# A decoder layer on eight cores: groups of 512 tokens, and the up projection by seven block products

## The diff under test

Cores 4 to 7 get a program of their own. All 1024 tokens go through the first feed-forward as two groups of 512 (t = 0 holds the own block). The gate and up tiles of a hidden block and the 512 tokens are taken as 2x2 blocks each (512 rows of weights by gate or up, 512 rows of x by 256 tokens), and their product is made with seven block products in place of eight (Winograd's form): four sums of weight blocks on GpSimd, four of token blocks, each of the seven products 4 x 3 matmuls of 256 columns, and sums of the results on VectorE and in PSUM. The low parts of products 5 and 6 are made by GpSimd, those of 0 to 4 by VectorE. Down products have 512 columns. The sums of the group norms are made by GpSimd and go through one matmul each, and the first group's norm runs beside the second group's feed-forward. The own projections come after the feed-forwards, as plain float32 products. Cores 0 to 3 keep the program of before with group A of one earlier block and the own (264 columns) and B of two blocks (256 columns). The core of the diff:

```diff
 NEW = SAMPLES * DQ
 NQ = P + NEW
-NEAR = 2
+NEAR = 1
 TA = NEAR * P + NQ
 OWN = NEAR * P
-FAR = NB - NEAR - 1
+NEAR_KEYS = (NEAR + 1) * P
+FAR = 2
 TB = FAR * P
-CH = TB // 2
+CH = TB
+V_PARTS = 5
+GROUP = 512
 H, HD = 16, 64
 F = 2816
...
+            def sum_weights(pool, J):
+                s2, a11, a12, a21, a22, s1, s4 = (raw_unit(J, pos) for pos in range(7))
+                gate_landed(pool, J)
+                up_landed(pool, J)
+                if J >= 2:
+                    pool.wait_ge(L["up_used"], 7 * (J - 2) + 5)
+                pool.tensor_tensor(s1, a21, a22, ALU.add).then_inc(L["w_sum"], 1)
+                pool.wait_ge(L["w_sum"], 4 * J + 1)
+                pool.tensor_tensor(s2, s1, a11, ALU.subtract).then_inc(L["w_sum"], 1)
+                pool.tensor_tensor(a21, a11, a21, ALU.subtract).then_inc(L["w_sum"], 1)
+                if J >= 2:
+                    pool.wait_ge(L["up_used"], 7 * (J - 1))
+                pool.wait_ge(L["w_sum"], 4 * J + 2)
+                pool.tensor_tensor(s4, a12, s2, ALU.subtract).then_inc(L["w_sum"], 1)
...
+            def low_weights(eng, J, p):
+                eng.wait_ge(L["w_high"], 7 * J + p + 1)
+                if p in (0, 1, 4):
+                    eng.wait_ge(L["w_sum"], 4 * J + {0: 3, 1: 4, 4: 4}[p])
+                elif p in (3, 5):
+                    eng.wait_ge(L["w_sum"], 4 * J + {3: 2, 5: 1}[p])
+                eng.tensor_tensor(low_unit(J, UNIT_OF[p]), raw_unit(J, UNIT_OF[p]), high_unit(J, UNIT_OF[p]).bitcast(F32), ALU.subtract) \
+                    .then_inc(L["w_low" if p < 5 else "w_low_pool"], 1)
...
+            def product_region(J, p):
+                x = X_BANK[J % 2]
+                bank, cols = {0: (x, T1), 1: (x, T0), 2: (x + 1, T0), 3: (x + 2, T0), 4: (x, T1), 5: (x + 1, T0), 6: (x + 2, T0)}[p]
+                return ps[:, bank, cols]
+            def up_pe(pe, J):
+                t, j = divmod(J, FT)
+                for p in range(7):
+                    if p == 0 and J >= 2:
+                        pe.wait_ge(L["silu"], 2 * (J - 2) + 1)
+                        pe.wait_ge(L["comb"], 5 * (J - 2) + 1)
+                    elif p == 2 and J >= 2:
+                        pe.wait_ge(L["comb"], 5 * (J - 2) + 4)
+                    elif p == 3 and J >= 2:
+                        pe.wait_ge(L["comb"], 5 * (J - 1))
+                    elif p == 4:
+                        pe.wait_ge(L["comb"], 5 * J + 1)
+                    elif p == 5:
+                        pe.wait_ge(L["comb"], 5 * J + 2)
+                    elif p == 6:
+                        pe.wait_ge(L["comb"], 5 * J + 3)
+                    if p < 5:
+                        pe.wait_ge(L["w_low"], 5 * J + p + 1)
+                    else:
+                        pe.wait_ge(L["w_low_pool"], 2 * J + p - 4)
+                    for kb in range(4):
+                        if j == 0 and kb % 2 == 0:
+                            pe.wait_ge(L["x_lo"], 14 * t + 2 * p + kb // 2 + 1)
+                        rows = slice(kb * P, (kb + 1) * P)
+                        for k, (w, x) in enumerate(((high_unit, xop_high), (high_unit, xop_low), (low_unit, xop_high))):
+                            mm = pe.matmul(product_region(J, p), w(J, UNIT_OF[p])[:, rows], x[:, p, kb, :],
+                                           start=(p in (0, 2, 3) and kb == 0 and k == 0), stop=(kb == 3 and k == 2), skip_group_check=True)
+                    mm.then_inc(L["up_used"], 1)
+            def down_pe(pe, G):
+                t, g = divmod(G, FG)
+                pe.wait_ge(L["d_low"], 2 * G + 2)
+                pe.wait_ge(L["hid_lo"], FT * t + 2 * g + 2)
+                for d in range(KB):
+                    if KB * G + d >= 2:
+                        pe.wait_ge(L["acc"], KB * G + d - 1)
+                    if (G, d) == (FG + 1, 0):
+                        pe.wait_ge(L["l_moved"], 1)
+                    elif (G, d) == (FG + 3, 0):
+                        pe.wait_ge(L["l_log"], 1)
+                    for k in range(2):
+                        for i, (w, x) in enumerate(((dhigh, gh), (dhigh, gl), (dlow, gh))):
+                            mm = pe.matmul(ps[:, 6 + d % 2, :], w[:, k, d * P:(d + 1) * P], x[:, hid_slot(FT * t + 2 * g + k), :],
+                                           start=(k == 0 and i == 0), stop=(k == 1 and i == 2))
+                    mm.then_inc(L["down_out"], 1)
...
+            def combine(dve, J, step):
+                x = X_BANK[J % 2]
+                if step == 0:
+                    dve.wait_ge(L["up_used"], 7 * J + 2)
+                    if J:
+                        dve.wait_ge(L["comb"], 5 * J)
+                    dve.tensor_reduce(u2[:, :], ps[:, x, :].rearrange("p (h n) -> p n h", h=2), mybir.AxisListType.X, ALU.add) \
+                        .then_inc(L["comb"], 1)
+                elif step == 1:
+                    dve.wait_ge(L["up_used"], 7 * J + 3)
+                    dve.wait_ge(L["comb"], 5 * J + 1)
+                    dve.tensor_tensor(u3[:, :], u2[:, :], ps[:, x + 1, T0], ALU.add).then_inc(L["comb"], 1)
+                elif step == 2:
+                    dve.wait_ge(L["up_used"], 7 * J + 4)
+                    dve.wait_ge(L["comb"], 5 * J + 2)
+                    if J:
+                        dve.wait_ge(L["h_done"], 2 * J)
+                    dve.tensor_tensor(c22[:, :], u3[:, :], ps[:, x + 2, T0], ALU.add).then_inc(L["comb"], 1)
+                elif step == 3:
+                    dve.wait_ge(L["up_used"], 7 * J + 6)
+                    dve.tensor_tensor(c21[:, :], u2[:, :], ps[:, x + 1, T0], ALU.add).then_inc(L["comb"], 1)
+                else:
+                    dve.wait_ge(L["up_used"], 7 * J + 7)
+                    if J:
+                        dve.wait_ge(L["silu"], 2 * J)
+                    dve.tensor_tensor(c12[:, :], u2[:, :], ps[:, x + 2, T0], ALU.add).then_inc(L["comb"], 1)
+            def silu_act(act, J, k):
+                if J >= 2:
+                    act.wait_ge(L["h_done"], 2 * (J - 2) + k + 1)
+                if k == 0:
+                    act.wait_ge(L["up_used"], 7 * J + 5)
+                    act.activation(gated[:, J % 2, T0], ps[:, X_BANK[J % 2], T1], ACT.Silu).then_inc(L["silu"], 1)
+                else:
+                    act.wait_ge(L["comb"], 5 * J + 5)
+                    act.activation(gated[:, J % 2, T1], c12[:, :], ACT.Silu).then_inc(L["silu"], 1)
+            def hidden(dve, J, k):
+                dve.wait_ge(L["silu"], 2 * J + k + 1)
+                dve.wait_ge(L["comb"], 5 * J + (4 if k == 0 else 3))
+                if J >= 2 and k == 0:
+                    dve.wait_ge(L["hid_hi"], J - 1)
+                    dve.wait_ge(L["hid_lo"], J - 1)
+                cols = (T0, T1)[k]
+                dve.scalar_tensor_tensor(out=hid[:, J % 2, cols], in0=gated[:, J % 2, cols], scalar=0.5,
+                                         in1=(c21, c22)[k][:, :], op0=ALU.mult, op1=ALU.mult).then_inc(L["h_done"], 1)
+            def hidden_high(act, J):
+                act.wait_ge(L["h_done"], 2 * J + 2)
+                if J >= 4:
+                    act.wait_ge(L["down_out"], hid_used_by(J - 4))
+                act.copy(gh[:, hid_slot(J), :], hid[:, J % 2, :]).then_inc(L["hid_hi"], 1)
+            def hidden_low(dve, J):
+                dve.wait_ge(L["hid_hi"], J + 1)
+                dve.wait_ge(L["h_done"], 2 * J + 2)
+                dve.tensor_tensor(gl[:, hid_slot(J), :], hid[:, J % 2, :], gh[:, hid_slot(J), :].bitcast(F32), ALU.subtract) \
+                    .then_inc(L["hid_lo"], 1)
+            def add_down(dve, G, d):
+                t, g = divmod(G, FG)
+                dve.wait_ge(L["down_out"], KB * G + d + 1)
+                if g == 0:
+                    dve.wait_ge(L["x_scaled"], KB * t + d + 1)
+                else:
+                    dve.wait_ge(L["acc"], KB * (G - 1) + d + 1)
+                dve.tensor_tensor(acc(t)[:, d, :], acc(t)[:, d, :], ps[:, 6 + d % 2, :], ALU.add).then_inc(L["acc"], 1)
...
+            def norm_mean(pe, t, bank):
+                pe.wait_ge(L["l_sum"], (KB - 1) * (t + 1))
+                pe.wait_ge(L["const_in"], 16 * len(SHARED_CONSTS))
+                pe.matmul(ps[:, bank, :], avg[:, :], lns[:, :], start=True, stop=True).then_inc(L["l_mean"], 1)
...
+            def forward_pe(pe):
+                for t in range(2):
+                    up_pe(pe, FT * t)
+                    for g in range(FG):
+                        G = FG * t + g
+                        up_pe(pe, FT * t + 2 * g + 1)
+                        if 2 * g + 2 < FT:
+                            up_pe(pe, FT * t + 2 * g + 2)
+                        down_pe(pe, G)
+                        if G == FG:
+                            pe.wait_ge(L["acc"], KB * (G + 1))
+                            norm_mean(pe, 0, 6)
+                        elif G == FG + 2:
+                            pe.wait_ge(L["acc"], KB * (G + 1))
```

(147 more changed lines are left out.)

1248 lines of the change are left out of this document (1142 added, 106 removed).

## The program it belongs to

```python
x = layer_norm(ALPHA * x + 0.5 * swiglu_half(x, w_ff1_up, w_ff1_down), ln1_g, ln1_b)
q, k, v, conv_in, gates = split(x @ w_in)
o_a = stick_breaking(q, k_all, v_all, ...)        # a query sees all earlier keys
y_b = conv_module(conv_in)                        # GLU, causal depthwise conv of 31 taps, LN, silu, w_proj_b
mix = (sigmoid(g_a) * (o_a @ w_proj_a) + sigmoid(g_b) * y_b) @ w_out
x = layer_norm(ALPHA * x + mix, ln2_g, ln2_b)
x = layer_norm(ALPHA * x + 0.5 * swiglu_half(x, w_ff2_up, w_ff2_down), ln3_g, ln3_b)

def swiglu_half(x, w_up, w_down):
    gate, up = split(x @ w_up)
    return (silu(gate) * up) @ w_down
```

## Where the time went without the edit

| | before |
|---|---|
| time, median of 3 | 1272.43 us |
| the profiled execution, its time | 1271.81 us |
| its span on the slowest core (core 6) | 1270.0 us |
| spans of cores 0 to 3 | 1189.9 to 1205.0 us, clock 0.927 to 0.929 |
| spans of cores 4 to 7 | 1269.2 to 1270.0 us, clock 0.994 to 0.995 |
| TensorE busy | 1245.4 us (98%) |
| VectorE, ScalarE, GpSimd busy | 661.8, 476.8, 315.8 us |
| chain that ended last | TensorE 94%, VectorE 3%, issue 2%, ScalarE 1% |

### One profiled run, no edit

One profiled execution on the slowest core, in us unless ns is written; L12 is line 12 of the kernel. 1 busy time (PEld: TensorE's weight loads), 2 busy tenths in 40 slices (PEclk: granted clock), 3 DMA queues, 4 the chain that ended last, 5 costly groups with the idle time before them and its releaser, 6 DMA issues.

```text
span 1270.0 us, 21192 instructions; the slowest of 8 cores (1189.9 to 1270.0 us)
## 1 busy us (share of the span) xinstructions
PE 1245.4 (98%) x8788; PEld 1221.6 (96%) x8788; DVE 661.8 (52%) x1115; ACT 476.8 (38%) x699; POOL 315.8 (25%) x166
## 2 busy tenths in 40 slices
PE   6999999999999999999999999999999999999997
PEld 6999999999999999999999999998989999999997
DVE  3222332232567576785764232568667866375443
ACT  4334433222554253443523312447436555311001
POOL 1565555556401102010033333223240000101000
PEclk8999999999999999999999999999999999999999
DMA  6654434442245354453552212231132212598992
GB/s 167 188 161 135 128 117 136 130 123 81 80 146 157 105 155 122 139 159 102 156 162 67 90 51 82 68 76 58 50 104 75 73 38 70 156 302 257 293 296 83
DMA packets 52521, 163.11 MB, mean 128 GB/s; under 512 B 7744, under 2 KB 13376, under 8 KB 52416
## 3 DMA queue, kind: packets, MB, share of 16 engines
q1 hardware_dynamic: 46752, 158.18, 42.7%
q10 hardware_dynamic: 5664, 3.48, 1.0%
HBM read 159.42 MB, written 2.22 MB: 127 GB/s over the span
## 4 chain that ended last, share of the span: by engine, by line
PE 94%; DVE 3%; issue 2%; ACT 1%; ACTq 0%; DVEq 0%
PE ps L549 39%; PE ps L875 11%; PE ps L575 9%; PE ps L673 7%; PE ps L562 4%; PE ps L1798 4%; PE ps L1789 3%; PE ps L2129 3%; PE ps L1026 3%; PE ps L564 2%; PE ps L1600 1%; PE ps L2055 1%; PE ps L1578 1%; PE ps L652 1%; PE ps L1866 1%
## 5 line engine op out<-in xcount | busy, mean ns | idle before, releaser
L487 POOL TENSOR_TENSOR wl<-raw,wh 128x1024 fp32r<-128x1024 f32 x117 | 281.3, 2417 | 625.6 <-ACT wh L482 625.6
L482 ACT CAST wh<-raw 128x1024 fp32r<-128x1024 f32 x202 | 208.2, 1047 | 329.1 <-PE ps L549 122.8
L549 PE MATMUL ps<-xb,wh 128*128 128x320 f32 x1408 | 265.6, 310 | 0.0
L549 PEld LDWEIGHTS ps<-xb,wh 128*128 128x128 f32 x1408 | 220.3, 188 | 1.6 <-issue 1.1
L549 PE MATMUL ps<-xa,wh 128*128 128x384 f32 x800 | 205.1, 338 | 0.0
L549 PE MATMUL ps<-xb,wl 128*128 128x320 f32 x704 | 160.3, 309 | 0.0
L549 PEld LDWEIGHTS ps<-xa,wh 128*128 128x128 f32 x800 | 145.0, 188 | 0.0
L549 PE MATMUL ps<-xa,wl 128*128 128x384 f32 x400 | 135.1, 338 | 0.0
L487 DVE TENSOR_TENSOR wl<-raw,wh 128x1024 fp32r<-128x1024 f32 x85 | 103.2, 1223 | 43.4 <-ACT wh L482 43.4
L549 PEld LDWEIGHTS ps<-xb,wl 128*128 128x128 f32 x704 | 117.7, 188 | 0.0
L955 DVE TENSOR_TENSOR acc_b<-acc_b,ps 128x640 f32<-128x640 f32 x80 | 65.6, 822 | 83.3 <-PE ps L875 83.3
(11 more groups left out here) (228 smaller groups left out, 2229.0 us busy)
## 6 DMA issues: line engine op xcount, KB each, us to landing
raw<-in_w_tiles SPq DMA_DIRECT2D x226, 512.0 KB, 4.6
w_ring<-in_w_tiles SPq DMA_DIRECT2D x66, 512.0 KB, 5.8
acc_b<-in_xb_t SPq DMA_DIRECT2D x8, 320.0 KB, 5.3
raw<-in_w_tiles SPq DMA_DIRECT2D x4, 256.0 KB, 4.1
acc_a<-in_xa_t SPq DMA_DIRECT2D x4, 196.0 KB, 8.7
acc_a<-in_xa_t ACTq DMA_DIRECT2D x4, 196.0 KB, 10.6
x_scratch<-cy ACTq DMA_DIRECT2D x1, 512.0 KB, 3.9
out_k_t<-ka ACTq DMA_DIRECT2D x1, 512.0 KB, 4.3
```

The costliest lines, as they stand in the source:

```text
L482: act.copy(high(n), place(PLACE_OF[n])).then_inc(S["w_high"], 1)
L487: eng.tensor_tensor(low(n), place(PLACE_OF[n]), high(n).bitcast(F32), ALU.subtract) \
L549: mm = pe.matmul(out, w(n, kb * P, (kb + 1) * P), x[:, part, kb, cols], start=(kb == 0 and k == 0), stop=(kb == KB - 1 and k == 2))
```

## On the chip

Slower: a run takes 11.5% more time than it did.

The changed kernel takes 1.1149 times as long as the kernel before (95% interval 1.0999 to 1.1299), 1421.77 us median against 1272.51. The forecast was 1290 us, 1238 to 1335. Cores 4 to 7 end at 1401.6 to 1409.5 us in the profiled execution, with a granted clock of 0.949 to 0.953 in place of 0.994; cores 0 to 3 came down to 1086.2 to 1102.0 us. The same kernel's undisturbed executions spread from 1411.3 to 1432.0 us, the longest with a lower clock (0.90 to 0.92) on cores 4 to 7, so differences between experiments under a per cent are not read.

A forecast was written before the change was run, and what follows sets the result against it. The prediction took TensorE to bound cores 4 to 7, which end last: 1272 us, minus 67 of work, plus 85 of waits, gives 1290 us, with 1238 to 1335 in 8 of 10 cases.

The forecast's parts named there:

- 85 us more waits: TensorE on cores 4 to 7: 52 us over twenty pairs, 12 group turn, 11 first norm, 10 start, stage end and own columns.
- TensorE's own work: Up projection 492 to 443 us, down 246 to 239, longer key products and GpSimd norm sums some 11 more: minus 67.
- The wait at the third down product: Feed-forward pairs: VectorE's return takes 5.3 us, two banks of down products cover 2.7, TensorE waits 2.6; twenty pairs plus 52.
- Scaled from rows of 384 columns: VectorE and ScalarE steps ending a pair: 0.4 + 0.4 + 0.4 + 0.6 + 0.9 us, with hand-overs 3.2.
- the long side: Idle gaps can bring the clock down, as on core 3 with 0.91 beside 15% idle; no us given.
- Start and turn: Turn between the two groups about 12 us, first group's norm 11; start, end of stage and own columns 10.
- The strongest other side: VectorE's return in feed-forward pairs is quicker or hidden, the 52 us shrink to 10: 1248 us; no chance of its own.

## Review

### Why the direction was right and the size was not

The forecast of 1290 us was 67 us less work for TensorE and 85 us more waits; the waits were far too small, and the lower clock was left out of the sum. The main cause of the loss is that the seven-product form gives VectorE and GpSimd much work in SBUF at the same time: an operation of VectorE with both inputs in SBUF waits until the one that GpSimd has begun has ended. With GpSimd's sums and low parts of weights replaced by writes of as many columns in the same order, reading nothing, the kernel took 1.062 times the time before, against 1.115 with the change: 68 of the 146 us. With GpSimd's writes half as long the ratio was 1.052, so it is not GpSimd's length. With plain products in place of the seven, and all else of the new grouping kept, it took 1.026: 113 us less, so the form cost more than the collisions alone. The rest of the form's cost is VectorE's added work and its order, of which one reordering gave back some 30 us; the parts overlap and do not add up.

A count over the records of the slowest core before (core 6, span 1270.0 us) and after (core 4, span 1409.5 us) splits the difference of 139.5 us. Each spacing of TensorE's starts is set against the median of its line and shape; what is over it by up to 1.3 medians is put down to the lower clock, what is more to idleness. Other ways of grouping the shapes move the rows by 5 to 10 us.

| us | before | after | GpSimd's weight work only writing (core 7, span 1341.0) |
|---|---|---|---|
| products at their median spacing | 1214 | 1146 | 1146 |
| spacing stretched, low clock | 24 | 65 | 50 |
| idle | 24 | 190 | 137 |

- **TensorE's own work: right.** The forecast was 67 us less, the count gives 68. Products of 256 columns came every 120 ns (starts at 212.24, 212.36, 212.48 us), as forecast from 147 ns for 320 columns and 172 for 384; those of 512 came every 227 to 229, forecast 226. At these spacings seven block products in place of eight, each narrower than before, take 49 us off 492: a tenth, not an eighth.
- **The wait at the third down product: right.** TensorE was to wait there, in each pair of hidden blocks, until VectorE had finished the hidden block, two low parts and one add; 52 us in all (its terms add up to 5.2 and not 5.3 us a pair, which changes little). VectorE's adds ended 46 us of TensorE's waits, and 42 where GpSimd's weight work only wrote and the durations were near those forecast. With the low parts of the next pair moved behind the first adds these were 20 us, and the kernel took 1.089 times the time before in place of 1.115.
- **The failed step: durations of VectorE taken as a constant, whatever GpSimd does.** "Scaled from rows of 384 columns" the hidden product was 0.4 us and the hidden low part 0.9. They took 1135 and 1382 ns on average, up to 2689 for the first. A low part of weights, put at 0.65 us, took 882 ns on average. With nothing of GpSimd's beside them the hidden product took 426 ns and the hidden low part 692; the combining steps that read a PSUM and an SBUF input kept their 420 ns beside GpSimd. The delay reached TensorE at a place that the forecast held free, the first combining step of the pair's next up unit: 39.5 us of waits, 9 when GpSimd's weight work read nothing. In the first group TensorE lost 5.0 us in each pair (36.1 us for 31.1 us of products), forecast 2.6, and 3.1 when that work read nothing.
- **It could be read before.** The row that was scaled had a mean of 659 ns; its spread, and that of a convolution step with both inputs in SBUF, were these (trace of the kernel before, ns least/median/greatest):

```profile
L743 DVE TENSOR_TENSOR gla<-tma,gha x22: 557/559/2447, 28.7 to 280.0; 128x384 fp32r<-128x384 f32 x22
```

```profile
L1118 DVE SCALAR_TENSOR_TENSOR taps<-glu,wdw,taps x224: 333/347/2545, 372.3 to 674.4; 128x128 f32<-128x128 f32 x112
```

  The longest took four and seven times the median. Two of the 22 and ten of the 224 took over 1.5 times it, each while a low part of GpSimd ran. Before, GpSimd's weight work stood mostly beside VectorE's idle time (88 of its 283 us had VectorE busy); afterwards 402 of 577 us had. The Trainium skill, "SBUF — State Buffer", section "Who interferes with whom", says that VectorE with two inputs in SBUF contends with a GpSimd instruction that reads SBUF and not with one that only writes. The trace agrees: the hidden product had 426 ns median and 427 greatest with GpSimd's fills, 928 and 2689 with its subtractions and sums. The Trainium skill, "SBUF — State Buffer", section "Summary: rules for kernel authors", has it that the second one to issue is blocked until the first has finished; here the product issued 0.11 us into a 2.4 us subtraction took 2.57 us.
- **The clock: named as the long side, not in the sum.** With TensorE's waits of up to 5.6 us the granted clock in the feed-forward was 0.93 to 0.97, where it had been 1.00; the count has 41 us more of stretched spacing, 15 of which went when GpSimd's weight work stopped reading.
- **Start and turn: too small.** The first down product began at 77.6 us, where three up units of 10.1 us after the first product at 23.1 would end by 54. From the tenth down block to the thirteenth it took 141.7 us where products alone need 93: 48 us for the turn, the first group's norm and the usual loss of the pairs; the forecast had 23 for turn and norm. A part of this is the same collisions: with GpSimd's weight work only writing it was 34 us, and the first down product came 48 us after the first up product in place of 55. The block sums and low parts of tokens have both inputs in SBUF as well; a low part took VectorE 0.68 us alone and up to 1.78 beside GpSimd.
- **After the feed-forward: left out.** Key and value products wait for low parts that GpSimd makes at 2.7 to 2.9 us a tile on average: 21 us (15.4 + 5.9), and 23 (15.5 + 7.1) in the run whose feed-forward weight work only wrote. The kernel before had these stages nearly free of waits.
- **The strongest other side** (VectorE's return quicker or hidden, 1248 us) did not come: VectorE's return was slower than in the sum. Putting two low parts on GpSimd in place of VectorE, which the change also does, made no difference: with both back on VectorE the ratio was 1.113.

What stays open: how the last 2.6% (1.012 to 1.040) that remain with plain products divide by cause; no run separates them. The trace of that run (core 5, span 1295.8 us) bounds them: TensorE's idle time by the count above is 75 us where it was 24, 40 of them in the feed-forward and 35 behind it, while its products at their median spacing take 33 us less than before.

### What to carry to other kernels

Before work is moved to GpSimd or VectorE, list which operations have both inputs in SBUF, and count the time in which both engines would have such work; the duration of one alone is not what it will take, and the greatest beside the median shows it at once. A scheme that saves an eighth of TensorE's products pays only if the sums around it fit in time that the other engines have idle, and here TensorE's holes were paid twice, as 166 us of idle time and as 41 us of stretched spacing at a lower clock. In an engine that works in order, put what frees a PSUM bank ahead of what is needed a stage later: that alone gave some 30 us. A collision cost time here only where TensorE came to wait for the engine that it delayed: with plain products the hidden low part stayed at 1310 ns, and TensorE waited for VectorE's adds for 15 us in all.

### What the runs showed that was not expected

- GpSimd's fills of 512 columns (0.53 us each) ran beside 49 of the 88 hidden products of VectorE, which have two inputs in SBUF, and none of the 88 took over 427 ns; no such fill took over 532.
- GpSimd is held up in turn: its sum of 512 columns takes 1.26 us by itself (at 14.00 us of the span) and 1.7 beside VectorE's; where both engines have a row of such operations each waits for the other in turn, as between 211.25 and 217.87 us of the changed kernel's trace.
- Products of float32 parts with a new weight tile each cost their columns at 2.4 GHz plus 12 to 15 ns at every width seen: 120 ns for 256 columns, 147 for 320, 172 for 384, 228 for 512.
- Cores 0 to 3, with 27% fewer columns (392 + 320 to 264 + 256), gained 9%, and had a granted clock of 0.89 to 0.91.
